# The merge's products in 16-bit parts, and roots by logarithm and exponential

### What does this kernel compute?

```python
# T = 1088 tokens (1024 of a prompt, 64 of samples), D = 1024, all f32
def rms_norm(x, w):
    return x * rsqrt(mean(x * x, -1) + 1e-6) * w

def layer(x, c, ...):
    h = rms_norm(x, norm1_w) * (1 + sc1) + sh1
    proj = h @ w_in                       # q, k, v, z, xbc, dt, ga, gs
    o_attn = stick_breaking(q, k, v)      # (T, 512)
    y = ssd(...)                          # (T, 1024)
    y = rms_norm(y in 2 groups of 512, ssm_norm_w)
    merged = sigmoid(ga) * (o_attn @ w_br_attn) + sigmoid(gs) * (y @ w_br_ssm)
    x = x + g1 * (merged @ w_out)
    h = rms_norm(x, norm2_w) * (1 + sc2) + sh2
    return x + g2 * peer(h)               # experts with rows of peer_u, peer_v
# then a final rms_norm(x, norm_f_w)
```

### Which lines change?

The merge's four operands (o, y, the merged h and the weights) are scaled by powers of two and split into a high and a low f16 part, ScalarE making the high part and VectorE the rest, and each f32 product becomes three f16 products. Powers of two come from the largest values: those of the weights are found in the projection by a new sweep with one buffer (20 sweeps), that of o at the head of the merge, and those of y and the merged h are bounded by their norms and units. The parts of y lie in the space of x, so x is loaded again in chunks behind the last branch product; the parts of h lie in the space of y. The loops of the merge are unrolled. In every norm the root and the reciprocal become a logarithm and an exponential with scale -0.5 on ScalarE, with both functions in one table set. The diff, cut to its core:

```diff
     def squares(self, act, loaded=None):
+        act.preload_act_table_set("natural_log_exp_and_others")
...
     def roots(self, act):
+
+        def root(i):
+            t0, n = self.splits[i]
+            r = self.rstd[:, t0:t0 + n]
+            act.wait_ge(self.logged, i + 1)
+            act.activation(r, r, ACT.Exp, scale=-0.5).then_inc(self.rooted, 1)
+
         for i, (t0, n) in enumerate(self.splits):
             act.wait_ge(self.summed, i + 1)
-            act.activation(self.rstd[:, t0:t0 + n], self.psum[:, i, 0:n], ACT.Sqrt,
+            act.activation(self.rstd[:, t0:t0 + n], self.psum[:, i, 0:n], ACT.Ln,
                            bias=self.s["const"][:, C_EPS:C_EPS + 1],
-                           scale=1.0 / (self.chunks * P)).then_inc(self.rooted, 1)
+                           scale=1.0 / (self.chunks * P)).then_inc(self.logged, 1)
+            if i > 0:
+                root(i - 1)
+        root(len(self.splits) - 1)
...
     def vector(self, dve):
-        for i, (t0, n) in enumerate(self.splits):
-            dve.wait_ge(self.rooted, i + 1)
-            r = self.rstd[:, t0:t0 + n]
-            dve.reciprocal(r, r).then_inc(self.scaled, 1)
-        dve.wait_ge(self.scaled, len(self.splits))
+
+        dve.wait_ge(self.rooted, len(self.splits))
...
+        w_sweep = Sweep(nc, ctx, sem, "proj_w", s["w_tops"], 1)
+        W_FIRST = (CH_X // RING) * PASS
+        W_AFTER = {0: 0, 2: 1, 4: 2, 5: 3, 7: 4}
...
+                def load_weights(x):
+                    t, k = x // W_PASS, x % W_PASS
+                    if k == 0:
+                        src = a["w_attn"][2 * t:2 * t + 2].rearrange("m p k e -> p m (k e)")
+                        to = w_sweep.buf[0].rearrange("p (m c) -> p m c", m=2)
+                    else:
+                        of = a["w_ssm"] if k < 3 else a["w_out"]
+                        src = of[2 * t + (k - 1) % 2].rearrange("p k e -> p (k e)")
+                        to = w_sweep.buf[0]
+                    if x:
+                        pool.wait_ge(w_sweep.swept, x)
...
-                def passing(swept, *ks):
+                def pass_weights(t, k):
+                    w_sweep.wait_loaded(dve, t, W_PASS, k)
+                    if k == 0:
+                        out = s["w_tops"][:, t:t + 1] if isinstance(t, int) else s["w_tops"][:, bass.ds(t, 1)]
+                    else:
+                        n = t * 2 + (4 + (k - 1) % 2 + (k - 1) // 2 * KC)
+                        out = s["w_tops"][:, n:n + 1] if isinstance(t, int) else s["w_tops"][:, bass.ds(n, 1)]
+                    dve.tensor_reduce(out, w_sweep.buf[0], AX.X, ALU.max,
+                                      apply_absolute_value=True).then_inc(w_sweep.swept, 1)
+
+                def passing(swept, *ks, weights=None):
                     for k in ks:
                         sweep.vector(dve, swept, PASS, k)
-
-                def turn(i, work=None, swept=None):
+                        if weights is not None and k in W_AFTER:
+                            pass_weights(weights, W_AFTER[k])
...
+        y16 = x_flat.bitcast(F16).rearrange("p (x k t) -> p x k t", x=2, t=T)
+        h16 = y[:, :, :].rearrange("p k t -> p (k t)").bitcast(F16).rearrange("p (x k t) -> p x k t", x=2, t=T)
+        o16 = sb("o_parts", [P, 2, NA, T], F16)
+        wa = sb("wa", [P, NA, P])
+        wb = sb("wb", [P, KC, P])
+        wa16 = sb("wa_parts", [P, 2, 2, NA, P], F16)
+        wb16 = sb("wb_parts", [P, 2, 2, KC, P], F16)
...
+                for n in range(1, STEPS_ALL):
+                    load_w(n)
+                    if 1 <= n < KC - 1:
+                        load_gates(n + 1)
+                    if n == KC:
+                        sp.wait_ge(br_done, KC * NS)
+                        for k in range(KC):
+                            sp.dma_start(x[:, k, :], a["x"][:, k, :]).then_inc(x_back, 16)
...
+                def attn(m, j):
+                    t0, n = SPLITS[j]
+                    if m:
+                        pe.wait_ge(banks_taken, (m - 1) * NS + j + 1)
+                    for k in range(NA):
+                        triple(pe, ps[:, j, 0:n], lambda x: wa16[:, m % 2, x, k, :], lambda z: o16[:, z, k, t0:t0 + n],
+                               k == 0, k == NA - 1)
+
+                def ssm(m, j, k):
+                    t0, n = SPLITS[j]
+                    mm = triple(pe, ps[:, NS + j, 0:n], lambda x: wb16[:, m % 2, x, k, :],
+                                lambda z: y16[:, z, k, t0:t0 + n], k == 0, k == KC - 1)
+                    if k == KC - 1:
+                        mm.then_inc(br_done, 1)
+
                 group[0].tensor(pe)
+                scales.turn(pe, 0)
                 group[1].tensor(pe)
...
+                scales.spread_out(pe, 0)
+                pe.wait_ge(o_split, NA)
+                for m in range(KC):
+                    pe.wait_ge(w_split, m + 1)
+                    for j in range(NS):
+                        if m == 0 and j == 0:
+                            pe.wait_ge(group[0].rooted, NS)
+                        attn(m, j)
+                        turn_fill(m, j)
+                    if m == 0:
+                        pe.wait_ge(group[1].rooted, NS)
+                        for k in range(KC):
+                            pe.wait_ge(y_split, k + 1)
+                            for j in range(NS):
+                                ssm(m, j, k)
+                            if 1 <= k <= 5:
+                                turn_fill(m, NS + k - 1)
+                        continue
+                    for j in range(NS):
+                        for k in range(KC):
+                            ssm(m, j, k)
+                            if k == 3:
+                                turn_fill(m, NS + 2 * j)
+                        if j < NS - 1:
+                            turn_fill(m, NS + 2 * j + 1)
+                for m in range(KC):
+                    pe.wait_ge(w_split, KC + m + 1)
+                    u = m % 2
+                    if m < 2:
+                        pe.wait_ge(banks_taken, KC * NS)
+                    else:
+                        pe.wait_ge(mix_taken, m - 1)
+                    for j, (t0, n) in enumerate(SPLITS):
+                        for k in range(KC):
+                            if m == 0 and j == 0:
+                                pe.wait_ge(mix_split, k + 1)
+                            mm = triple(pe, ps[:, u * NS + j, 0:n], lambda x: wb16[:, m % 2, x, k, :],
+                                        lambda z: h16[:, z, k, t0:t0 + n], k == 0, k == KC - 1)
+                            if k in (1, 4) or k == 6 and j < NS - 1:
+                                turn_fill(KC + m, 3 * j + (1, 4, 6).index(k))
+                        mm.then_inc(mix_done, 1)
...
+                def lead_w(n):
+                    if n < KC:
+                        act.wait_ge(wa_in, 16 * (n + 1))
+                    act.wait_ge(wb_in, 16 * (n + 1))
+                    if n >= 2:
+                        if n < KC + 2:
+                            act.wait_ge(br_done, (n - 1) * NS)
+                        else:
+                            act.wait_ge(mix_done, (n - KC - 1) * NS)
+                    if n < KC:
+                        scaled(wa16[:, n % 2, 0, :, :], wa[:, :, :], scales.value[:, S_A:S_A + 1])
+                    s_b = S_B if n < KC else S_W
+                    scaled(wb16[:, n % 2, 0, :, :], wb[:, :, :], scales.value[:, s_b:s_b + 1]).then_inc(w_hi, 1)
+
+                def lead_mix(m):
+                    act.wait_ge(br_taken, (m + 1) * NS)
+                    scaled(h16[:, 0, m, :], h[:, m, :], unit[:, S_MIX:S_MIX + 1]).then_inc(mix_hi, 1)
+
                 group[0].squares(act)
                 group[1].squares(act)
                 group[0].roots(act)
+                act.wait_ge(scales.ready, 1)
+                for k in range(NA):
+                    scaled(o16[:, 0, k, :], o[:, k, :], scales.value[:, S_O:S_O + 1]).then_inc(o_hi, 1)
+                lead_w(0)
                 group[1].roots(act)
                 to_rows.begin(act)
-                with act.Fori(0, 2 * KC) as i:
+                act.wait_ge(o_split, NA)
+                for k in range(KC):
+                    act.wait_ge(y_normed, k + 1)
+                    scaled(y16[:, 0, k, :], y[:, k, :], norm_scale[:, k:k + 1]).then_inc(y_hi, 1)
+                for m in range(STEPS_ALL):
                     for at in range(PASS * Turned.FILLS):
-                        to_rows.scalar(act, i, PASS, at // Turned.FILLS, at % Turned.FILLS, SWEPT)
-                act.wait_ge(mix_taken, KC + 2)
-                norm.scalar(act)
+                        to_rows.scalar(act, m, PASS, at // Turned.FILLS, at % Turned.FILLS, SWEPT)
+                        if at == 1 and m + 1 < STEPS_ALL:
+                            lead_w(m + 1)
+                        if at == 3 and 1 <= m < KC:
+                            lead_mix(m - 1)
+                        if at == 0 and m == KC:
```

(157 more changed lines are left out.)

95 lines of the change are left out of this document (45 added, 50 removed).

### Where does the old version spend its time?

How to read it: one execution, slowest core, us unless ns; L and a number is a source line. 1 busy time by engine, 2 the same in 40 slices (tenths; PEclk the granted TensorE clock), 3 DMA queues, 4 the chain that set the end, 5 groups by cost and what they waited for, 6 DMA issues and landing times. The chain is left out here.

```text
span 4442.7 us, 67600 instructions
## 1 busy us (share of the span) xinstructions
PE 4222.2 (95%) x24296; PEld 2485.5 (56%) x24296; DVE 3163.1 (71%) x5613; ACT 1422.5 (32%) x1948; POOL 986.9 (22%) x1022
## 2 busy tenths in 40 slices
PE   6999998999988899899999999999999999999997
PEld 2666664444465566566555556555654555555554
DVE  4347335455586544556889989888967988998897
ACT  3333432333321212321334444444442222222221
POOL 0000003322200011100142322222213333333331
PEclk8999998999997899999999999999999999999999
DMA  5762665555354677644487777778788888888883
GB/s 224 241 204 102 218 224 180 154 151 157 108 171 134 259 281 278 246 144 145 163 286 265 280 282 266 290 259 306 264 291 302 301 298 296 294 301 293 287 300 114
DMA packets 422568, 1039.36 MB, mean 234 GB/s; under 512 B 38514, under 2 KB 209138, under 8 KB 413746
## 3 DMA queue, kind: packets, MB, share of 16 engines
q0 software_dynamic: 112896, 396.43, 27.0%
q1 hardware_dynamic: 251986, 403.51, 26.4%
q10 hardware_dynamic: 57440, 236.35, 13.9%
HBM read 809.89 MB, written 226.27 MB: 233 GB/s over the span
## 5 line engine op out<-in xcount | busy, mean ns | idle before, releaser
L486 PE MATMUL dot_ps<-h_parts,u_parts 128*128 128x416 f16 x6144 | 1113.7, 340 | 4.8 <-ACT gelu L2773 4.8
L486 PEld LDWEIGHTS dot_ps<-h_parts,u_parts 128*128 128x128 f16 x6144 | 594.2, 98 | 458.4 <-issue 9.2
L486 PE MATMUL totals_ps<-act_parts,v_parts 128*128 128x416 f16 x3072 | 545.7, 340 | 10.5 <-DVE h L3441 8.2
L499 PE MATMUL in_ps<-h_parts_in,in_parts 128*128 128x384 f16 (+1 forms) x3168 | 515.2, 319 | 4.5 <-DVE in_parts L876 4.5
L486 PE MATMUL totals_ps<-onehot_space,u_parts 128*128 128x416 f16 x2304 | 448.2, 340 | 4.5 <-DVEq L3528 4.5
L486 PEld LDWEIGHTS totals_ps<-act_parts,v_parts 128*128 128x128 f16 x3072 | 301.1, 98 | 251.4 <-DVE h L3441 8.6
L3550 POOL DMA_INDIRECT rows_in<-in_v,row_v x204 | 303.6, 1488 | 505.6 <-DVE h L3450 492.8
L499 PEld LDWEIGHTS in_ps<-h_parts_in,in_parts 128*128 128x128 f16 x3168 | 310.8, 98 | 171.0 <-DVE in_parts L876 4.6
L2671 POOL DMA_INDIRECT u_rows_in<-tmp_u_rows,row_u x192 | 249.5, 1299 | 565.0 <-DVE row_dot L3035 535.1
L2773 ACT ACTIVATE gelu<-dot_ps,units 128x416 f32<-128x416 f32 x256 | 155.3, 607 | 617.4 <-PE dot_ps L486 588.4
L486 PEld LDWEIGHTS totals_ps<-onehot_space,u_parts 128*128 128x128 f16 x2304 | 225.8, 98 | 185.2 <-DVEq L3527 4.9
(11 more groups left out here) (430 smaller groups left out, 6468.6 us busy)
## 6 DMA issues: line engine op xcount, KB each, us to landing
u_chunks<-in_u SPq DMA_DIRECT2D x128, 512.0 KB
tmp_g<-gelu ACTq DMA_DIRECT2D x128, 416.0 KB
tmp_w<-h ACTq DMA_DIRECT2D x26, 2048.0 KB, 9.5
onehot_space<-tmp_g SPq DMA_DIRECT2D x32, 1664.0 KB, 12.8
tmp_u_rows<-proj_rows ACTq DMA_DIRECT2D x64, 512.0 KB, 5.4
attend_v_sweep<-in_v ACTq DMA_DIRECT2D x64, 512.0 KB, 4.1
merge_sweep<-in_u POOLq DMA_DIRECT2D x64, 512.0 KB, 9.3
tmp_u_rows<-merge_rows ACTq DMA_DIRECT2D x64, 512.0 KB, 5.9
```

The source lines that it names most:

```text
L486: mm = pe.matmul(bank, left(x), right(y), start=first and x == 0 and y == 0, stop=last and x == 1)
L499: mm = pe.matmul(bank(q), left(x), right(y, t0, n), start=first is not None and x == 0 and y == 0, stop=last is not None and x == 1)
```

### How fast was the old version?

| what | us |
|---|---|
| time, median of 3 runs (lowest, highest) | 4447.1 (4441.1, 4447.29) |
| span of the profiled execution | 4442.7 |
| TensorE busy (PE) | 4222.2 (95%) |
| VectorE busy (DVE) | 3163.1 (71%) |
| ScalarE busy (ACT) | 1422.5 (32%) |
| GpSimd busy (POOL) | 986.9 (22%) |
| first branch product to last product of the merge | 1490.7 to 1853.2 (starts) |

### What was predicted before the run?

The prediction took the merge to be bound by TensorE. Products -48 us, norms -12 us and +18 us given back summed to -42 us, so 4405 us, range 4383 to 4425.

### What happened to the run time?

New time over old: 1.0044, so close to no change.

The changed kernel takes 4465.35 us (median of 4 runs, 4460.89 to 4469.95) against 4447.19 us before (4 runs): a ratio of 1.0044, interval 1.0032 to 1.0056. It is slower by some 18 us, where 42 us less were forecast. The profiled execution has a span of 4464.1 us, 21.4 us over that of before.

The account below looks back on a forecast made before the run.

Parts of the forecast that it names:

- VectorE and ScalarE get the splits, and have room for them: In the merge: VectorE and ScalarE take the splits, some 4 us a step, and have room; no term in the sum.
- Three f16 products cost 0.10 us less than one f32 product, -48 us over 480: In the merge's two loops: an f32 product takes 0.59 us, three f16 ones 0.49 us; -48 us over 480 products.
- The sweep's ring will be late at times, +8 us: In the second loop: 5.5 MB a step means 340 GB/s, so the ring of four is sometimes late: +8 us.
- The head costs +5 us: At the merge's head: finding o's largest value and splitting o and y before y's products costs +5 us.
- Three norms lie bare, some 4 us each, -12 us: The first norm, the one behind the merge and the last stand exposed and save some 4 us each: -12 us.
- The turn between the loops waits, +3 us: Between the merge's two loops: the turn waits for one more split, +3 us.
- Small stalls in the projection, +2 us: In the projection: twenty more sweeps lie on VectorE, which has room; small stalls cost +2 us.
- The strongest way to the other side: DMA holds the second loop, weight sweeps stall the projection 8 us for four turns, head 15 us: 4452 us; slower 0.04.

### Why was the prediction wrong?

**The main cause.** The change made the kernel slower because the weights of the merge come too late for the new step that they go through. SyncE waits for the end of a step before it asks for the next gates, and the next weights stand behind the gates in its order; at the turn of the loops they stand behind eight chunks of x (4.4 MB). Before, only TensorE's next step wanted them. Now ScalarE must split them early in the step before, and its copies of the transposed rows stand behind that split, so TensorE stands at its transposes. In the changed kernel ScalarE waited 67.8 us for weights and TensorE 41.1 us for ScalarE's copies, and the granted clock of the first loop was 0.89. TensorE was busy for 54 us less in the two loops than before and idle for 60 us more. With the weights asked for ahead of the gates' wait and of x, the waits for the copies fell to 1.8 us, the clock rose to 0.99, the two loops went from 372 to 320 us, and the kernel took 4423.09 us in place of 4465.35, under the 4447 us of before. A head of the merge that is 17.9 us longer and a merge that begins 4.4 us later make up the rest of the loss; the kernel with the weights ahead still has both and is faster than before, so without the late weights they would not have turned the sign.

**"VectorE and ScalarE get the splits, and have room for them": this step failed.** It put the splits at nothing by busy shares. Room there was: ScalarE was busy for 61.79 of 212 us in the first loop of the changed kernel, and TensorE waited for VectorE for 0.4 us in both loops together. What ScalarE lacked was its operand at its place in a fixed order, and no share of busy time shows this. The order could have been read from the code: the load of the weights stands behind a wait for the end of a step, its consumer near the start of the next. In the changed kernel's trace the 512 KB asked for at 1649.24 us let ScalarE go on at 1659.41, some 10 us later.

**"Three f16 products cost 0.10 us less than one f32 product, -48 us over 480": right in its direction, undersized.** Four f32 products 384 wide took 2.58 us from start to start, 0.645 us a product; twelve f16 ones take 1.95 us, 0.163 us each, so three take 0.49 us and save 0.155 us. At a width of 320 one f32 product took 0.54 us and three f16 ones 0.41 us. Over the 480 products that is some 70 us, and TensorE's busy time in the two loops fell by 69 us (355 to 286 us) where the weights came in time. The forecast took 0.59 us a product from the difference of two loops, and 0.163 us as the mean of both widths from the page's row of the projection, where the steady pace of the merge gives 0.154; two small errors took a third off their difference. With the weights ahead the two loops take 320 us against 365 before, 45 us less, and with the sweeps of w_query moved as well 316 us. That this is near 48 is luck: 69 us less work and 24 us more idle time. The Trainium skill (FP8 and Floating Point Precision, TensorE Precision Notes) states that true FP32 takes four passes through the array; the trace agrees, as 4 x 0.163 is 0.65 us.

**"The sweep's ring will be late at times, +8 us": the term was undersized, its reason half wrong.** TensorE waited 25.6 us for the sweep's chunks in the changed kernel, against 2.9 us before, and 23.4 us in the second loop alone with the weights ahead. The prediction held the rate of DMA to be the limit, at 5.5 MB a step with x among it. But 297 GB/s over 150 us are 5.6 MB a step before the change, without x, and 309 GB/s over 160 us are 6.2 MB with it, so the 16 us a step that it counted on would have wanted, as an estimate from these, some 385 GB/s and not 340. Moving VectorE's two w_query sweeps ahead of its wait for the products cut these waits to 7.5 us and took the kernel to 4412.95 us, with the same bytes at 352 GB/s: GpSimd had stood before its w_query load in its order, with the next sweeps' loads behind it. With x read back one chunk a step the one long wait of 7.2 us went and shorter ones came, with no gain. The Trainium skill (DMA: Bandwidth & Descriptors, Issuing engines are not separate DMA queues) says that transfers started by several engines run on the same 16 DMA engines and interleave. No run here isolates what one queue's bytes cost another's.

**"The head costs +5 us": it cost 17.9.** The term counted VectorE's work and left out the order of the engines. o landed 11.8 us after it was asked for, its largest value took 4.7 us, and TensorE stood before the turn of that value with the sums of the second group behind it; the scales then waited for those sums. With the sums first the head was 5.0 us shorter and the kernel took 4454.68 us, of which loops shorter by 9 us, not explained, are a part. The rest, by the timeline alone, is the splits of o and of the first weights, VectorE's normalization of four chunks of y (4.9 us) ahead of the weights' rest, and two table loads of 1.28 us in the squares, where before there was one, ahead of the roots. The Trainium skill (ScalarE: Activation LUTs, What ACT_TABLE_LOAD costs) gives 1283 ns for the load and some 1380 ns of drain beside it. The trace shows the 1.28 us and no such drain: ScalarE's next activations start at 1475.01 and 1480.43 us, within 0.02 us of the loads' ends.

**"Three norms lie bare, some 4 us each, -12 us": only the last did.** The last norm gave 5.4 us. The first is hidden behind the products of the modulation (-0.4 us), and in the norm behind the merge the reciprocals ran beside TensorE's sums, all but the last, while a table load now stands ahead of its squares: -1.1 us. Together -7 us, a term mis-sized by counting reciprocals and not what ended last. A fourth norm, that of y's groups, wasn't counted: with the merge's products left in f32 and only the new norms and sweeps, the first loop took 208.6 us in place of 214.9, as a wait of 2.4 us for y behind its reciprocals was gone and the clock at the head of the loop was 1.00 in place of 0.82.

**"The turn between the loops waits, +3 us": it did not.** From the last branch product to the first product with w_out it took 1.4 us, less than the 2.2 us before. The wait came a few products later, at the second chunk of w_out behind x: ScalarE stood 17.7 us there and TensorE 15.2 us.

**"Small stalls in the projection, +2 us": none.** With the old merge and the new sweeps the projection ended no later.

**Not foreseen: 4 to 8 us ahead of the merge.** In the traces of the changed kernel and of all five variants attention (499.1 to 502.5 us from the first product of its scores to the last, against 497.0) and the ssd phase took longer though their code is the same. The variant with the products in f32 has it too, so they aren't the cause. Which other part of the change does it wasn't isolated, there is one trace of each kernel, and the cause stays open.

The strongest way to the other side was priced at 4452 us by a DMA limit of the second loop, stalls in the projection and a head of 15 us. Its head came true (17.9 us), the stalls did not, and the second loop fell from 160 to 147 and 139 us with the same bytes. The time went further, by the late weights, which were in no rival.

### What carries over to other kernels?

When a change puts an engine between a load and its consumer, move the load's place in the issue order with it: ask when it is issued, how long it takes to land, and what else of that engine stands behind the new wait. Busy shares say whether there is room, not whether the operand is there; an engine at 30% can stop one at 95% by its order alone. For each term that takes an instruction away, look at which wait ends last there, before counting it. And price an instruction from start to start in a stretch without waits: 0.59 us in place of 0.61, and 0.163 in place of 0.154, made 48 us of 70.

### What did the runs show of the hardware that was not expected?

A stop can cost TensorE more than its length. After waits of 4.5 and 8.3 us for ScalarE's copies the next 12 products of width 384 took 4.04 and 4.05 us in place of 2.11 us, and the granted clock of the first loop was 0.89 (a mean of the levels of 1.2 and 2.4 GHz) against 0.99 once the waits were gone; before the change it was 0.98. The same products kept TensorE busy for 178.20 us at 0.89 and for 164.35 us at 0.99.

In slices of some 5 us DMA reached some 420 GB/s in the second loop, before the change and after it, while its mean there was 309 GB/s in the changed kernel. The 313 GB/s of a stretch that already had a share of 0.86 were thus no limit: 352 GB/s at 0.94 over 138 us were reached by a change of order.
